# Moving the fp32-to-bf16 casts of 34 weight tiles of a decoder layer's post stage between blocks

**Trace summary.** How to read it: one execution, slowest core, us unless ns; L and a number is a source line. 1 busy time by engine, 2 the same in 40 slices (tenths; PEclk the granted TensorE clock), 3 DMA queues, 4 the chain that set the end, 5 groups by cost and what they waited for, 6 DMA issues and landing times.

```text
span 2770.2 us, 58218 instructions; the slowest of 8 cores (2733.5 to 2770.2 us)
## 1 busy us (share of the span) xinstructions
PE 2101.5 (76%) x19585; PEld 1701.9 (61%) x19585; DVE 1643.5 (59%) x3432; ACT 1348.3 (49%) x3176; POOL 158.6 (6%) x297
## 2 busy tenths in 40 slices
PE   3656465767577888877888788877887788978887
PEld 3545354555456767665766577656765676767666
DVE  1424464746445666676666675767657766676632
ACT  1334565446432665356534654466436652765231
POOL 1100000000000000000001000110001000100000
PEclk8877676889888999999999999999999999999999
DMA  9896889498876625683569545873578356835645
GB/s 184 188 223 161 192 208 216 145 205 197 150 187 218 227 88 189 229 278 126 183 207 305 193 143 176 276 255 100 191 258 273 123 191 224 278 104 187 236 135 176
DMA packets 147662, 541.98 MB, mean 196 GB/s; under 512 B 19200, under 2 KB 21456, under 8 KB 146496
## 3 DMA queue, kind: packets, MB, share of 16 engines
q1 hardware_dynamic: 117648, 412.06, 44.9%
q0 software_dynamic: 29728, 126.19, 21.7%
HBM read 541.78 MB, written 75.83 MB: 223 GB/s over the span
## 4 chain that ended last, share of the span: by engine, by line
PE 34%; DMA 20%; DVE 20%; ACT 13%; issue 12%; DVEq 1%; SPq 0%; ACTq 0%; POOL 0%; POOLq 0%
PE PS L461 15%; DMA wslot<-scr 7%; PE PS L2184 5%; PE PS L470 4%; DVE tmpA_p L1383 3%; DMA wslot<-w_in 2%; DMA XF_p<-sgdn 2%; DMA scr<-wslot 2%; DMA WA_p<-cmv 2%; DVE hnT_p L443 2%; ACT xn_p L417 1%; DVE WA_p L1738 1%; PE PS L1659 1%; DMA mkp<-OG_p 1%; DVE SCs_p L1061 1%
## 5 line engine op out<-in xcount | busy, mean ns | idle before, releaser
L461 PE MATMUL PS<-hnT_p,wslot 128*128 128x256 bf16 x7424 | 927.6, 282 | 211.6 <-DMA wslot<-scr 70.4
L461 PEld LDWEIGHTS PS<-hnT_p,wslot 128*128 128x128 bf16 x7424 | 729.0, 101 | 352.4 <-issue 249.8
L1383 DVE SCALAR_TENSOR_TENSOR tmpA_p<-CIN_p,CF,tmpA_p 128x256 f32<-128x256 f32 x576 | 273.3, 483 | 199.4 <-ACT CIN_p L1318 157.0
L2184 PE MATMUL PS<-wslot,FA_p 128*128 128x256 bf16 x1408 | 172.4, 277 | 9.4 <-DMA wslot<-scr 9.4
L2309 DVE TENSOR_TENSOR FA_p<-tmpA_p,PS 128x256 bf16<-128x256 f32 x176 | 73.6, 418 | 170.5 <-PE PS L461 91.0
L1659 PE MATMUL PS<-WA_p,WB_p 128*128 128x128 bf16 (+1 forms) x512 | 102.3, 258 | 71.7 <-DVE WA_p L1738 27.7
L2184 PEld LDWEIGHTS PS<-wslot,FA_p 128*128 128x128 bf16 x1408 | 136.1, 99 | 28.1 <-issue 12.0
L480 PE MATMUL PS<-still,CB 128*128 128x512 bf16 x428 | 117.4, 418 | 27.5 <-ACT CIN_p L1318 13.6
L470 PE MATMUL PS<-wslot,FA_p 128*128 128x256 bf16 x1024 | 122.0, 273 | 14.9 <-DVE FA_p L2036 11.1
L1790 ACT ACTIVATE N_p<-PS 128x512 bf16<-128x512 f32 x96 | 57.2, 595 | 138.5 <-PE PS L1674 87.9
L1317 ACT ACTIVATE tmpA_p<-PS,CF 128x256 f32<-128x256 f32 x192 | 89.2, 464 | 66.0 <-PE PS L461 65.7
(11 more groups left out here) (444 smaller groups left out, 4328.0 us busy)
## 6 DMA issues: line engine op xcount, KB each, us to landing
wslot<-scr SPq DMA_DIRECT2D x652, 512.0 KB, 5.1
wslot<-w_in POOLq DMA_DIRECT2D x36, 512.0 KB, 16.1
scr<-wslot SPq DMA_DIRECT2D x36, 512.0 KB, 11.3
XF_p<-cmk POOLq DMA_DIRECT2D x32, 512.0 KB, 7.2
wslot<-scr SPq DMA_DIRECT2D x32, 384.0 KB, 5.7
ORX_p<-xp POOLq DMA_DIRECT2D x8, 1024.0 KB, 8.3
XF_p<-xp POOLq DMA_DIRECT2D x8, 1024.0 KB, 7.0
yp<-XF_p POOLq DMA_DIRECT2D x8, 1024.0 KB, 7.3
```

Source lines behind the costliest of these rows:

```text
L461: ins = E.e.matmul(pb(b, ntok), lhsT=wv(t, k, ncols, j * 128, 128), rhs=src[:, k * ntok:(k + 1) * ntok], start=(k == 0), stop=(k == nk - 1))
L1383: E.e.scalar_tensor_tensor(out=CACC[r][:], in0=CIN[cc % 8][:, i:i + TB], scalar=cw[:, i * 24 + cc:i * 24 + cc + 1], in1=CACC[r][:], op0=AL ...
L2184: ins = E.e.matmul(pb(b, WC)[0:P.tw, :], lhsT=P.FA[:, kk * P.tb + tau * P.tw: kk * P.tb + (tau + 1) * P.tw], rhs=wv(tiles[g][1], k, WC, 0, ...
```

**Old kernel.**

- time, median of 3 runs: 2774.51 us (2774.15 to 2858.62)
- the profiled execution: 2771.7 us, span of its slowest core 2770.2 us
- TensorE matmul busy: 2101.5 us, 76%
- VectorE, ScalarE, GpSimd busy: 59%, 49%, 6%
- chain that ended last, by engine: PE 34%, DMA 20%, DVE 20%, ACT 13%, issue 12%
- chain, its largest DMA part: wslot<-scr, 7%
- mean granted TensorE clock of the core: 0.903
- DMA: 541.98 MB, mean 196 GB/s
- DMA share in 40 slices of 69 us, tenths: 9896889498876625683569545873578356835645

**Computes.**

```python
def layer(x, s_ret, s_gdn, conv_buf, mk, mv, pos0, ...):
    y, s_ret, s_gdn, conv_buf = mixer_block(rmsnorm(x, norm_mix_g), s_ret, s_gdn, conv_buf, pos0, w_in,
                                            ret_gn_g, w_branch_a, gdn_conv_w, gdn_a_log, gdn_dt_bias,
                                            gdn_norm_g, w_branch_b, w_out)
    x = x + y
    x = x + cross_attn(rmsnorm(x, norm_x_g), mk, mv, w_xq, w_xo)
    x = x + swiglu(rmsnorm(x, norm_ffn_g), w_gate, w_up, w_down)
    return x, s_ret, s_gdn, conv_buf

def mixer_block(...):
    proj = (h @ w_in).astype(f32)      # retention q,k,v,gate; DeltaNet qkv,gate; two branch gates
    ...                                # retention and gated-DeltaNet recurrences
    merged = jax.nn.sigmoid(ga) * y_a + jax.nn.sigmoid(gb) * y_b
    return merged @ w_out, s_ret_new, s_gdn_new, conv_new

def swiglu(h, w_gate, w_up, w_down):
    return (jax.nn.silu(h @ w_gate) * (h @ w_up)) @ w_down
```

**Patch.** Of the 54 tiles of PRE, 20 stay (8 of the branches and the 12 of w_out, w_xq and w_xo): 12 are cast in the sample steps of block 0 and 8 in the projection of block 1, one behind each of its first 8 groups. The other 34 (22 of w_gate and w_up, 12 of w_down) are cast from fp32 into their slots at their first use, the post stage of block 0, which runs in block 1, and are not stored there. Half of them (LATE, 17: the w_gate tiles and every second w_down tile) are cast from DRAM to DRAM in block 2's projection, ahead of their second use. The others (TWICE, 17) are cast into their slots again at their second use, in block 2, and stored from the slot. From the third use on all are loaded from the scratch as before. The GpSimd queue's other transfers of blocks 1 and 2 are put among the casts in another order.

```diff
--- before.py
+++ after.py
@@ -109,6 +109,7 @@
 DOWN_PARTS = ((0, 8), (1024, 8), (2048, 6))
 NSLOT = 6
 BR_TILES = 2
+N_PRE = 20
 
 
 
@@ -329,11 +330,14 @@
 
 
         plan, NW_PROJ, NW_BRANCH, NW_POST = weight_plan()
-        first_use, last_use = {}, {}
+        first_use, second_use, last_use = {}, {}, {}
         for i, key in enumerate(plan):
+            if key in first_use:
+                second_use.setdefault(key, i)
             first_use.setdefault(key, i)
             last_use[key] = i
-        kept = lambda i: plan[i][0] != "ph" and is_cast(i) and last_use[plan[i]] > i
+        keep_use = lambda key: second_use[key] if key in TWICE else first_use[key]
+        kept = lambda i: plan[i][0] != "ph" and is_cast(i) and plan[i] not in LATE and last_use[plan[i]] > i == keep_use(plan[i])
         scratch = {}
         for key, i in first_use.items():
             if last_use[key] > i and key[0] != "ph":
@@ -343,7 +347,7 @@
             W, _, nk, _, ncols = key
             return WD[W][W_AT[key]:W_AT[key] + 128 * nk * ncols].rearrange("(p c) -> p c", c=nk * ncols)
 
-        is_cast = lambda i: first_use[plan[i]] == i and plan[i] not in PRE
+        is_cast = lambda i: plan[i] not in PRE and (first_use[plan[i]] == i or (plan[i] in TWICE and second_use[plan[i]] == i))
         arrives = lambda i: (f"w_cast{i % NSLOT}" if is_cast(i) else f"w_load{i % NSLOT}", i)
 
         def next_tile(E):
@@ -356,20 +360,23 @@
 
         branch_at = 8 + NW_PROJ + 1
         PRE = plan[branch_at:branch_at + NW_BRANCH] + [k for k in plan[branch_at + NW_BRANCH:branch_at + NW_BRANCH + NW_PROJ + NW_POST] if k[0] != "w_in"]
-
-        PRE_AT = lambda b: b + (b + 1) // 2
+        PRE, again = PRE[:N_PRE], PRE[N_PRE:]
+        LATE, TWICE = again[::2], again[1::2]
+        PRECAST = PRE + LATE
+
+        PRE_AT = lambda b: b * 3 // 4
 
         def pool_precast(E, key):
-            n = PRE.index(key)
+            n = PRECAST.index(key)
             E.e.dma_start(out=scratch[key], in_=w_src(key)).then_inc(*K.to(f"w_pre{n // 4}", n, 16))
 
         def stored(E, key):
 
-            if key in PRE:
-                g = PRE.index(key) // 4
-                E.wait_ge(f"w_pre{g}", min(g * 4 + 3, len(PRE) - 1))
+            if key in PRECAST:
+                g = PRECAST.index(key) // 4
+                E.wait_ge(f"w_pre{g}", min(g * 4 + 3, len(PRECAST) - 1))
             else:
-                E.wait_ge(f"w_kept{first_use[key] % NSLOT}", first_use[key])
+                E.wait_ge(f"w_kept{keep_use(key) % NSLOT}", keep_use(key))
 
         def slot_free(E, i):
             if i >= NSLOT and plan[i - NSLOT][0] == "ph":
@@ -2413,33 +2420,32 @@
             cast(NW_BRANCH)
             io_x_norm(E, 1)
             io_x_post(E, 0)
-            n = PRE_AT(NS)
-            gates = [(1, kind, o // 128) for kind, _, _, o in proj_tiles(1) if kind in GATE or kind == "qkv"]
-            for key in gates[::2]:
+            gates_of = lambda blk: [(blk, kind, o // 128) for kind, _, _, o in proj_tiles(blk) if kind in GATE or kind == "qkv"]
+            for key, pre in zip(gates_of(1), PRE[PRE_AT(NS):]):
                 E.wait_ge("mm", key)
-                pool_precast(E, PRE[n])
-                n += 1
-            for name, l, count in [("lv_mm", l, 2) for l in range(4)] + [("v_mm", l, 2) for l in range(3)] + [("ff", c, 2) for c in (2, 6, 10)]:
-                if name == "ff":
-                    E.wait_ge("mm", (0, "ff", l))
-                else:
-                    E.wait_ge(name, (((1, 0), 0), l))
-                for key in PRE[n:n + count]:
-                    pool_precast(E, key)
-                n += count
-            assert n == len(PRE)
+                pool_precast(E, pre)
             for blk in range(1, NBLK):
-                cast(NW_PROJ + NW_POST + NW_BRANCH)
+                if blk > S_NORM + 1:
+                    cast(NW_PROJ + NW_POST + NW_BRANCH)
                 if blk == S_NORM + 1:
                     E.wait_ge("fin", (blk - 2, NT - 1)); E.wait_ge("mm", (blk - 2, "down", NQ - 1, NT - 1))
                     E.e.dma_start(out=X[1], in_=xs).then_inc(*K.to("s_x", 1, 16))
+                    for key, pre in zip(gates_of(blk)[::2], LATE):
+                        E.wait_ge("mm", key)
+                        pool_precast(E, pre)
                     E.wait_ge("res", (SB, "out", NQ - 1, 0))
                     E.e.dma_start(out=xmid, in_=X[1]).then_inc(*K.to("s_xmid", 0, 16))
                     io_qmid(E)
+                    for pre in LATE[len(gates_of(blk)[::2]):]:
+                        pool_precast(E, pre)
+                if blk <= S_NORM + 1:
+                    cast(NW_PROJ + NW_POST - NQ * len(DOWN_PARTS) + NSLOT - 1)
                 io_gfin(E, blk - 1)
                 if blk < LAST:
                     io_tabs(E, blk + 1)
                     io_x_norm(E, blk + 1)
+                if blk <= S_NORM + 1:
+                    cast(NQ * len(DOWN_PARTS) - NSLOT + 1 + NW_BRANCH)
                 io_out(E, blk - 1)
                 keys, values = SEQS.get(blk + 1, []), VSEQS.get(blk + 1, [])
                 if keys or values:
```

**Forecast.** The prediction took the kernel to wait for data where the change acts. Block 0 -35, block 1 -20 and block 2 +30 us summed to -25 us, 2749 us, 8 times in 10 between 2710 and 2788 us.

**Effect.** The edit cost 0.61% of the run time.

Before 2774.5 us, after about 2791 us: the changed kernel is slower by 0.6%, ratio 1.0061 with a 95% interval of 1.0035 to 1.0086 (17 us of 2774.5, 10 to 24). The forecast was 2749 us.

What follows compares the result with a forecast made beforehand.

Steps and rivals of the forecast that it cites:

- Block 0 loses 12 casts: Block 0's sample steps wait for 52 us of DMA time in casts; without them 35 us come off the end.
- The prices of transfers: All 16 engines: at most 4.3 us per cast to DRAM, 3.6 us into a slot, about 1.6 us per load or store.
- Block 1 gives 20 us: Block 1: 35 us off its first part, mostly projection relief, and 15 us onto its denser feed-forward.
- Block 2 turns DMA-bound: Block 2: 134 us more DMA work on 153 us busy, 287 us in 284 us, taken as +30 us.
- The prediction's own slow case: Block 2 stretches by 52 us, block 1's feed-forward costs 30 us more than taken, sample steps give only 35 us: 2800 us.
- Blocks from 3 on keep their time: Blocks from 3 on: no change in time, so they add nothing to the sum.
- A wait of order: Block 2: SyncE's queue waits for casts, delaying loads; later stores should return at least 15 us. No chance given.
- The place alone: Block 2: casts stand in a busy projection; moving them to the mixers should save 12 to 22 us overall. No chance given.

**Why the prediction was wrong.**

The cause of the slower time: block 2 took 65.1 us more (283.0 to 348.1 us, mean of the cores), because the second casts of the 34 feed-forward tiles and their stores put 129 us of DMA time into a block with 131 us idle, and most of it into stages that had little idle. With the tiles stored at their first use, in block 1, and nothing cast or stored in block 2, the block took 283.4 us; with the 17 casts to DRAM alone it took 314.7 us, and with the other 17 casts, into slots, and their stores on top 348.1 us. So the casts to DRAM cost 31.7 us and the casts into slots with their stores 33.4 us. The prediction had +30 us for all of them.

Point by point, what the prediction said and what came:

- Block 0 loses 12 casts, 52 us of DMA time, which takes 35 us off the end. It was 35.1 us, and on core 0 TensorE's waits for sample states fell by 30.4 us of its 35.4 (44.4 to 14.0 us). The place was right; the 35 us had no working behind them, so that they fit so closely is in part luck.
- The prices of transfers, as time of all 16 engines (4.3 us for a cast to DRAM, 3.6 us into a slot, 1.6 us for a load or a store). Their sum held: 134 us more were forecast in block 2, and core 0 shows 0.82 x 344 - 0.54 x 284 = 129 us.
- Block 1 gives 20 us: 35 us off its projection and mixers, 15 us onto its feed-forward. It was 12.5 us, by other terms. The projection was to lose 12 casts; it lost two. The kernel before issued 10 there, behind every second group of matmuls, and the changed kernel issued 8, one behind each. So the projection stayed DMA-bound and took 4.6 us more, and the relief came in the mixers (-23.2 us): 18.6 us off both together in place of 35. In the feed-forward and behind it 6.2 us were added in place of 15.
- Block 2 turns DMA-bound and takes 30 us more. This is the step that failed, and it turned the sign. The amount was right and its conversion into time wrong. The prediction compared 287 us of work with 284 us of time, as if the engines could be filled evenly. But most of the idle time of before was in the mixers (share 0.33 over 94 us), and most of the work went elsewhere: ten casts into a projection of 43 us at share 0.74, which had 11 us idle, and the casts and stores of 17 tiles into the last 96 us, at 0.60 and 0.67, which had 36 us idle. The projection lost 24.4 us, the feed-forward and what follows 30.7 us, the mixers 9.9 us. Taken by stage before the run, 43 us of casts on 11 us idle are 32 us for the projection, and 61 us of casts and stores on 36 us idle are 25 us for the end: 57 us, near the 65. The prediction's own slow case, block 2 longer by 52 us as block 1 had been, was closer and still short by 13 us; it came without the other half of that case, since block 1's feed-forward added less than was taken and not more.
- Blocks from 3 on keep their time. Block 3 took 283.6 us before and 284.0 us after.

The measured sum is -35.1 - 12.5 + 65.1 = +17.5 us; the timed ratio of 1.0061 is 17 us.

Two rivals were tried. A wait of order: the SyncE queue stood 103 us at its head until second casts had landed. With each such store issued three tiles later the waits fell to 32 us, with the DMA share of the feed-forward at 1.00, and block 2 gave 8.9 us of its 65, though the later stores also held their slots longer. So order is a small part. The place alone: with all 17 casts to DRAM issued in the mixers (ten had been in the projection) the projection was back at 44.0 us, and the mixers took 16.7 us more; block 2 gave 7.2 us, and the whole came to a ratio of 1.0015 (0.9996 to 1.0035); with the later stores as well it came to 1.0009 (0.9978 to 1.0041), which can't be told from it. With the other 17 tiles stored at their first use, and so half of the DMA work kept out of block 2, the same move gave 5.3 us there (314.7 to 309.4 us), and that kernel was the fastest: 0.9977 (0.9957 to 0.9997) of the kernel before.

TensorE's granted clock went with the waits: in the projection of block 2 it was 1.00 of full speed, 2.4 GHz, before, and 0.75 after, when TensorE was busy for 36.1 of 64 us. On core 0 its busy time in all of block 2 rose from 241.1 to 254.8 us, so about 14 of the 60 us lost there are slower matmuls and the rest is idle.

What stays open: of the two kernels with 17 casts to DRAM in block 2, the one with them in the mixers was 17 us faster than the one with them from the projection on by the timed ratios (0.9977 and 1.0037), but only 4.7 us ahead at the end of block 2 in the profiled executions. By its trace the faster one reaches that point 3.5 us later than the kernel before, while it is timed 0.2% faster, so that gain isn't explained. Nor is it settled how much of the 26.4 us that its mixers lost is the burst in which the casts were issued, and how much the queueing any placement there would bring. Casts spread evenly over the mixers weren't tried.

**What to carry to other kernels.**

Price moved DMA work stage by stage, not by the block: take a stage's idle DMA time from its window and subtract it from the work that lands in it. What remains is a first estimate of the time, and no more: it gave 57 us where 65 were measured, and 32 us for 17 casts issued from the projection on, where block 2 took 31.7 us longer; but 10 us for the same casts in a burst in the mixers, which took 26.4 us longer. An average of 0.54 over a block hid stages at 0.74 and at 0.33. Putting work off can multiply it: here it gave 35 us in block 0 and 12.5 us in block 1, and the second casts and their stores cost 65 us in block 2. When casts are issued behind TensorE's own groups, look at how dense they are in each stage before counting a stage as relieved.

**What the runs showed of the hardware.**

A weight load takes longer to land when casts are in flight, though SyncE issued the one and GpSimd the others: the median load landed after 4.5 us in a block without casts and after 18.5 us in a stretch with 17 casts, at a DMA share of 0.92. The Trainium skill, DMA: Bandwidth & Descriptors, section "Issuing engines are not separate DMA queues", says that transfers of all issuing engines run on the same 16 DMA engines and interleave; the trace agrees, with those two numbers.

A share of 0.9 isn't one rate. In block 2's projection the engines moved 248 GB/s at a share of 0.74 with loads alone, and 185 GB/s at 0.95 with casts between them; in the mixers with 17 casts 161 GB/s at 0.92. Part of that is in the count: the profile counts a cast by the 512 KB that it writes (8.8 MB on the queue of the 17 casts), and not by the 1 MB that it reads. With the other 8.7 MB read, added to 19.0 MB counted in 118 us, the mixers with 17 casts come to about 234 GB/s, an estimate, still less than the 248 GB/s at 0.74. A cast to DRAM took 4.2 to 4.6 us of all 16 engines (its queue's share there, 0.605 x 118 over 17, is 4.2; 0.92 x 118 less 0.33 x 94, over 17, is 4.6), a load of the same tile 1.6 us: the cast of a tile is worth almost three loads, and the GB/s of a page understates how full the engines are.
